# Feed-forward: down operands on ScalarE's DMA queue, low parts over two weight slots, token sums ahead of the norm's root

## The chip, the core and the metric

The kernel runs on one core of one Trainium2 chip. The metric is device time in microseconds (us), the median of several runs. A TensorE is called PE below, VectorE DVE, ScalarE ACT, GpSimd POOL, SyncE SP; PEld is TensorE's weight load. A DMA is issued by an engine's instruction queue (SPq is SP's) and lands later.

## What is computed

One step of a two-layer decoder for 1024 prompt tokens and 64 sample tokens, with the same weights for both. Layer 0 mixes dilated window attention with a state-space layer, layer 1 is windowed attention with sinks. Only the feed-forward part of each layer is touched here:

```python
x = x + rmsnorm(mix, prm['g_post_mix'][i])
hf = rmsnorm(x, prm['g_pre_ffn'][i])
f = jnp.square(jax.nn.relu(hf @ prm['w_ff1'][i])) @ prm['w_ff2'][i]
x = x + rmsnorm(f, prm['g_post_ffn'][i])
```

`hf` is 1088 tokens by 1024 features, `w_ff1` is 1024 x 4096, `w_ff2` is 4096 x 1024, all float32.

## The kernel before

Features lie on partitions, tokens on columns (1092 with padding; HALF = 544, QUARTER = 272). A float32 operand is split into a high part (a cast to fp32r) and a low part (the operand less its high part), and a product is three matmuls: high weight by high operand, low by high, high by low. ACT makes the high parts of the activations (`op_highs`, L1916; `highs_of_t`, L1886), DVE the low parts (`op_lows`, L2666; `lows_of_t`, L2625), POOL both parts of the weights (`split_products`, L798, L799, L816 to L822) into a ring `w_ring`.

Most of the feed-forward uses seven products for a 2 x 2 block product (`PRODUCTS`, M1, M2, M6, M5, M7, M3, M4 in this order), each of 24 matmuls (L1385). This needs sums of weights (POOL, L816 to L822) and sums of operands. Weights come in 32 slots per layer: slots 0 and 1 are plain, 2 to 15 are fast up slots (`up_fast`), 16 to 31 fast down slots, two to a block (`down_block`, eight blocks).

The head. The residual and the norm end with the norm's root: ACT takes logarithms of three chunks of the sums of squares (`log_of_sums`), then one exponential (`inverse_root`), and DVE waits for it at the end of `residual` (`inverse`, L2122). PE meanwhile runs slot 0 and slot 1. DVE then scales slot 0's results (L2612), mixes them (`mixtures(0)`), and makes 16 token sums (`raw_t`, L2618): 12 in one row, 4 after the low parts TQ2L. Four of the inputs are copies scaled by ACT (L1895), made after the root; they overwrite `XA`, so ACT first waits (`x_out`) for the three stores of `x_keep` (L636). `taken` (L2631) evicts slot 1's four quarters; PE's M1 of slot 2 waits for two of them, M2 for the third, M5 for the fourth; M7 waits for ACT's second copy (L1929), which stands behind a square that waits for DVE's first sum of slot 2 (L2674, L2676).

The up slots. Each slot's hidden tile is squared by ACT, mixed by DVE (`mixtures`, L2604 to L2607) and stored by SP to the DRAM tensor `hid` (`store_hid`, three DMAs). The two buffers are `TMP` (even slots) and half of `XA` (odd slots). SP also issues the weight loads (`feed_ff`) and batches of DRAM to DRAM copies for the caches (`copy_batch`: two DMAs of a batch in layer 0, five in layer 1 with part 0, two with part 1).

The down blocks. A block's seven operands (544 KB each) are loaded from `hid` by SP (`load_hid`, L686) into two raw buffers, the halves of `TMP`. A load into a buffer waits (`op_made`) until the low part two operands before it is made. ACT makes the high part as soon as the load has landed and the product of the block before that used the operand's place has ended (second slot of a block); DVE makes the low part behind its sum of that product. So all seven low parts of the next block fall into a block's second slot (`every`), and none into its first. DVE adds each product to `XA` (`accumulate`, L2719, L2723); PE's product j waits for the sum of product j - 2, as there are two halves of PSUM. For the first block the operands 0 to 3 are loaded and split during slot 15, before slot 15's results are mixed; slot 15's hid store comes later and is used by the last block.

SP's order around this: the feeds of slots 16 and 17, hid loads 0 to 5 of block 0 with a wait for a low part before each, feed 18, slot 15's store, load 6, and then for every block: loads 0 and 1, a feed, loads 2 to 6 with their waits. After block 1's loads SP issues one DMA of 4368 KB that brings the old `x` back (`XDL`, L727) and two batches of copies, then a loop of six blocks with a batch in each.

## Time and profile before

| | us |
|---|---|
| median of 3 runs | 3466.89 |
| lowest and highest | 3462.76, 3468.05 |
| profiled execution, its own time | 3472.45 |
| its span, first to last instruction | 3470.7 |

PE is busy for 3137.5 us (90% of the span), DVE 1810.9 (52%), ACT 1056.0 (30%), POOL 1590.9 (46%). The feed-forward's fast products run from 1191 to 1881 us in layer 0 (with slots 2 to 31) and from 2598 to 3308 us in layer 1. A busy PE is not PE at its peak: what matters here is the idle time before its instructions, who ended it, and the clock it was granted.

### The profile page before, as it was taken

Reading aid. Unit: us, or ns where it says so; the run is one execution under the profiler, and the core shown is the slowest. Engines: PE = TensorE matmul, PEld = TensorE weight load, DVE = VectorE, ACT = ScalarE, POOL = GpSimd, SP = SyncE. Lnnn points to the kernel's source line nnn. Section 1 sums busy time; section 2 is a strip of 40 time slices with the busy share of each in tenths; the row PEclk is TensorE's granted clock in tenths of the full one; section 3 lists DMA queues with packets and bytes.
Section 4 is the critical chain, followed back from the end, with each engine's and each line's share of the span. In section 5 each row is a group of like instructions: output and inputs, shape, how many; then the busy total and the mean of one; then the engine's idle time right before and its main releaser. Section 6 shows DMA issues by size and latency. Waiting matters only on the chain.

```text
span 3470.7 us, 57005 instructions
## 1 busy us (share of the span) xinstructions
PE 3137.5 (90%) x22561; PEld 2992.8 (86%) x22561; DVE 1810.9 (52%) x2207; ACT 1056.0 (30%) x2112; POOL 1590.9 (46%) x946
## 2 busy tenths in 40 slices
PE   5999999995799899989998999897988998799988
PEld 4998998983598799989998899787978997799978
DVE  7625013034644755566766551573375555576654
ACT  3107035062143422221113430692252222111151
POOL 2220220210011599978996222100237998799821
PEclk8999999987799999999999999997999999899999
DMA  2321320348621245557554021002124555644311
GB/s 102 111 85 45 119 88 23 125 149 317 276 93 54 102 171 200 193 177 255 179 182 148 25 101 37 30 0 85 37 99 166 200 197 191 219 138 143 118 37 64
DMA packets 137369, 440.97 MB, mean 127 GB/s; under 512 B 21049, under 2 KB 40697, under 8 KB 114041
## 3 DMA queue, kind: packets, MB, share of 16 engines
q1 hardware_dynamic: 137224, 438.97, 35.6%
q8 instruction: 100, 1.64, 0.2%
q14 instruction: 45, 0.36, 0.0%
HBM read 327.37 MB, written 169.98 MB: 143 GB/s over the span
## 4 chain that ended last, share of the span: by engine, by line
PE 66%; DVE 15%; DMA 7%; ACT 6%; issue 4%; SPq 1%; ACTq 0%; DVEq 0%
PE psum L1385 25%; PE psum L977 21%; PE psum L1002 7%; DMA tmp<-hid 4%; PE psum L915 3%; PE psum L1049 3%; DVE tq L2666 3%; PE psum L1074 2%; PE psum L949 2%; DVE xa L2723 1%; DMA v_sb<-in_v_seen 1%; PE psum L1060 1%; DVE xa L2618 1%; DVE rs L2042 1%; ACT pr L1588 1%
## 5 line engine op out<-in xcount | busy, mean ns | idle before, releaser
L791 POOL CAST w_hi<-w_raw 128x2048 fp32r<-128x2048 f32 x49 | 99.6, 2033 | 1596.1 <-PE psum L977 965.6
L1385 PE MATMUL psum<-tq,w_ring 128*128 128x272 f32 x5088 | 664.4, 291 | 64.5 <-DVE xa L2723 34.5
L1385 PEld LDWEIGHTS psum<-tq,w_ring 128*128 128x128 f32 x5088 | 653.0, 190 | 70.0 <-DVE xa L2723 38.0
L1385 PE MATMUL psum<-h_lo,w_ring 128*128 128x272 f32 x3200 | 491.3, 291 | 16.3 <-DVE xa L2723 12.5
L799 POOL TENSOR_TENSOR w_ring<-w_raw,w_ring 128x1024 fp32r<-128x1024 f32 x240 | 467.5, 1948 | 19.2
L1385 PEld LDWEIGHTS psum<-h_lo,w_ring 128*128 128x128 f32 x3200 | 438.5, 191 | 22.7 <-DVE xa L2723 17.6
L2723 DVE TENSOR_TENSOR xa<-xa,psum 128x1088 f32<-128x1088 f32 x208 | 266.5, 1281 | 170.7 <-PE psum L1385 169.7
L2167 DVE TENSOR_TENSOR sm<-psum,mask 128x512 f32<-128x512 f32 (+1 forms) x160 | 94.4, 590 | 462.8 <-PE psum L1049 458.5
L1385 PE MATMUL psum<-h_hi,w_ring 128*128 128x272 f32 x1792 | 303.5, 292 | 30.2 <-ACT xa L1933 16.1
L977 PE MATMUL psum<-h_hi,w_hi 128*128 128x364 f32 x1392 | 309.3, 331 | 5.5 <-DVE h_lo L2032 5.5
L798 POOL CAST w_ring<-w_raw 128x1024 fp32r<-128x1024 f32 x240 | 262.5, 1094 | 109.3 <-PE psum L1385 78.8
L1385 PEld LDWEIGHTS psum<-h_hi,w_ring 128*128 128x128 f32 x1792 | 257.9, 192 | 31.6 <-ACT xa L1933 16.6
L977 PE MATMUL psum<-h_lo,w_hi 128*128 128x364 f32 x1104 | 245.4, 331 | 5.5 <-DVE h_hi L2072 5.5
L977 PEld LDWEIGHTS psum<-h_hi,w_hi 128*128 128x128 f32 x1392 | 244.3, 190 | 5.9 <-DVE h_lo L2032 5.7
L792 POOL TENSOR_TENSOR w_lo<-w_raw,w_hi 128x2048 fp32r<-128x2048 f32 x49 | 235.8, 4812 | 3.9
L1916 ACT ACTIVATE tq<-tmp 128x1088 fp32r<-128x1088 f32 x64 | 71.4, 1115 | 467.8 <-PE psum L1385 277.0
L1002 PE MATMUL psum<-w_hi,h_hi 128*128 128x256 f32 x648 | 185.5, 286 | 20.9 <-DVE h_lo L2032 19.2
L977 PEld LDWEIGHTS psum<-h_lo,w_hi 128*128 128x128 f32 x1104 | 192.5, 189 | 6.2 <-DVE h_hi L2072 5.8
L977 PE MATMUL psum<-h_hi,w_lo 128*128 128x364 f32 x864 | 191.7, 330 | 0.0
L1002 PE MATMUL psum<-w_hi,h_lo 128*128 128x256 f32 x648 | 184.2, 284 | 0.0
L2666 DVE TENSOR_TENSOR tq<-tmp,tq 128x1088 fp32r<-128x1088 f32 x64 | 129.7, 2028 | 71.9 <-ACT tq L1916 71.8
L1002 PE MATMUL psum<-w_lo,h_hi 128*128 128x256 f32 x576 | 163.7, 284 | 0.0
(365 smaller groups left out, 5902.2 us busy)
## 6 DMA issues: line engine op xcount, KB each, us to landing
w_raw<-in_wall SPq DMA_DIRECT2D x109, 1024.0 KB, 5.0
tmp<-hid SPq DMA_DIRECT2D x112, 544.0 KB, 3.8
kt_sb<-in_kt_seen SPq DMA_DIRECT2D x8, 2304.0 KB, 11.7
hid<-tmp SPq DMA_DIRECT2D x16, 1088.0 KB, 4.2
hid<-rs SPq DMA_DIRECT2D x32, 544.0 KB, 5.1
hid<-xa SPq DMA_DIRECT2D x16, 1088.0 KB, 4.2
va<-in_v_seen SPq DMA_DIRECT2D x8, 1152.0 KB, 12.8
v_sb<-in_v_seen SPq DMA_DIRECT2D x8, 1152.0 KB, 13.9
```

Of the source, the lines that this page charges most:

```text
L791: step(pool.tensor_copy(high[:, 0:n], raw[:, 0:n]))
L792: pool.tensor_tensor(low[:, 0:n], raw[:, 0:n], high[:, 0:n].bitcast(F32), ALU.subtract).then_inc(split, 1)
L798: step(pool.tensor_copy(hi, src))
L799: return pool.tensor_tensor(lo, src, hi.bitcast(F32), ALU.subtract)
L915: mm = pe.matmul(UNIT[m][:, c, :], w[:, kc, m * P:m * P + P], x[:, kc, c * CH:(c + 1) * CH], start=kc == 0 and w is WH and x is XH, stop=k ...
L977: mm = pe.matmul(UNIT[s][:, c, :], w[:, kc, cols], x[:, kc, c * CH:(c + 1) * CH], start=first, stop=last)
L1002: mm = pe.matmul(psum[:, 3 * s + c, 0:256], x[:, kc], w[:, kc, :], start=kc == 0 and x is XH and w is WH, stop=kc == KC - 1 and x is XL)
L1049: mm = pe.matmul(psum[:, k % 2, hh * 256:hh * 256 + nk * P], staged[:, h, :], K[:, kt], start=True, stop=True)
L1385: mm = pe.matmul(psum[:, bank + 2 * m + c, 0:QUARTER], w[:, kc, m * P:m * P + P], x[:, kc, c * QUARTER:(c + 1) * QUARTER], start=fresh and ...
L2167: dve.tensor_tensor(out, psum[:, k % 2, :].rearrange("p (h c) -> p h c", h=2)[:, :, 0:nk * P], m.unsqueeze(1).broadcast_to([P, 2, nk * P]) ...
L2666: dve.tensor_tensor(DOWN_FLAT[j][1], HID_RAW[j % 2], DOWN_FLAT[j][0].bitcast(F32), ALU.subtract).then_inc(op_made, 1)
L2723: ins = dve.tensor_tensor(out, out, src, ALU.subtract if name in ("M5", "M3") else ALU.add)
```

## The change

- The loads of down operands move from SP's program to ACT's (`act.dma_start`), between ACT's own instructions. Each waits there for what it waited for on SP (a low part that frees the buffer, the stores of `hid`).
- Raw buffers: five places with a semaphore each instead of two. Block 0 uses two free quarters of `XA` and the halves of `TMP`; later blocks use the halves of `TMP` and, for operand 6, `rs2`. Block 0's loads 0 and 1 are issued in slot 14, loads 2 to 5 in slot 15 after three of its four squares.
- DVE's low parts of the next block: operands 0 to 4 behind the sums 0, 1, 2, 4 and 5 of a block's second slot, operands 5 and 6 behind the sums 1 and 3 of the next block's first slot. In slot 15 low parts 2 and 3 come after its last eviction and before the first down sum, and its mixtures behind the third down sum.
- The head: ACT's four scaled copies, with the wait for `x_keep`'s stores, move ahead of the last logarithm; DVE makes the first eight token sums before it waits for the root; the mixtures of slot 0 move behind the low parts TQ2L; the fourth quarter of slot 1 is evicted after the low parts TQ3L.
- SP: `copy_batch(6, 0)` moves ahead of slot 14's store, `copy_batch(7, 0)` behind the loop; the 4368 KB load becomes eight of 546 KB, two before the loop and one in each turn; the feeds no longer stand behind waits for low parts.

The diff touches no line of PE's or POOL's program.

```diff
-        HID_RAW = [TMP[:, b, 0:PADS] for b in range(2)]
+        HID_RAW = [TMP[:, b, 0:PADS].rearrange("p (s n) -> p s n", s=2) for b in range(2)] \
+            + [rs2[:, 0:PADS].rearrange("p (s n) -> p s n", s=2), XA[:, 4:6, first], XA[:, 6:8, first]]
+        def raw_at(j, first_block):
+
+            return (3, 4, 0, 1, 3, 4, 0)[j] if first_block else (0, 1, 0, 1, 0, 1, 2)[j]
...
-                def load_hid(b, j):
-
-                    src = hid[bass.ds(b * 2, 2), :, HID_AT[PRODUCTS[j]], :].rearrange("s p n -> p s n")
-                    sp.dma_start(HID_RAW[j % 2].rearrange("p (s n) -> p s n", s=2), src).then_inc(hid_in[j % 2], 16)
...
                 feed_ff(16, 0)
+                copy_batch(6, 0)
                 store_hid(14, 0)
                 feed_ff(17, 1)
-                sp.wait_ge(hid_out[0], houts[0].at)
-                sp.wait_ge(hid_out[1], houts[1].at)
-                load_hid(0, 0)
-                load_hid(0, 1)
-                for j in range(2, 6):
-                    sp.wait_ge(op_made, ops.at + j - 1)
-                    load_hid(0, j)
                 feed_ff(18, 0)
                 store_hid(15, 1)
-                sp.wait_ge(op_made, ops.at + 5)
-                load_hid(0, 6)
-                sp.wait_ge(hid_out[1], houts[1].at)
-
-                def block_loads(b, u):
-
-                    sp.wait_ge(op_made, ops.add(7))
-                    load_hid(b, 0)
-                    load_hid(b, 1)
-                    feed_ff(u, 1)
-                    for j in range(2, 7):
-                        sp.wait_ge(op_made, ops.at + j - 1)
-                        load_hid(b, j)
-
-                block_loads(1, 19)
-                sp.dma_start(XDL, x_keep).then_inc(x_in, 16)
-                copy_batch(6, 0)
+
+                def load_old(m):
+
+                    sp.dma_start(XDL[:, bass.ds(m, 1), :], x_keep[:, bass.ds(m, 1), :]).then_inc(x_in, 16)
+
+                load_old(6)
+                load_old(7)
+                feed_ff(19, 1)
+                with turns(sp, 6, {wmd: 10, stored: n_copies[1]}) as i:
+                    feed_ff(i * 2 + 20, 0)
+                    load_old(i)
+                    copy_batch(i, 1)
+                    feed_ff(i * 2 + 21, 1)
                 copy_batch(7, 0)
-                with turns(sp, 6, {wmd: 10, ops: 7, stored: n_copies[1]}) as i:
-                    feed_ff(i * 2 + 20, 0)
-                    block_loads(i + 2, i * 2 + 21)
                 copy_batch(6, 1)
                 copy_batch(7, 1)
...
                 log_of_sums(1)
+                act.wait_ge(sq_made, squ.at)
+                act.wait_ge(x_out, X_OUT[layer])
+                for k in range(4):
+                    act.activation(XA[:, k, second], XA[:, k, second], ACT.Copy, scale=G[:, layer, 2, k:k + 1]).then_inc(b12_made, 1)
                 log_of_sums(2)
...
                     act.wait_ge(ready, n)
-                act.wait_ge(x_out, X_OUT[layer])
-                for k in range(4):
-                    act.activation(XA[:, k, second], XA[:, k, second], ACT.Copy, scale=G[:, layer, 2, k:k + 1]).then_inc(b12_made, 1)
...
-                def op_highs(js):
+                def load_hid(b, j, first_block=False):
+
+                    at = raw_at(j, first_block)
+                    src = hid[bass.ds(b * 2, 2), :, HID_AT[PRODUCTS[j]], :].rearrange("s p n -> p s n")
+                    act.dma_start(HID_RAW[at], src).then_inc(hid_in[at], 16)
+
+                def op_highs(js, first_block=True):
 
                     for j in js:
-                        act.wait_ge(hid_in[j % 2], hin[j % 2].add(16))
-                        act.activation(DOWN_FLAT[j][0], HID_RAW[j % 2], ACT.Copy).then_inc(op_high, 1)
-
-                def up_fast(par, first_slot=False, last_slot=False):
+                        at = raw_at(j, first_block)
+                        act.wait_ge(hid_in[at], hin[at].add(16))
+                        act.activation(halved(DOWN_FLAT[j][0]), HID_RAW[at], ACT.Copy).then_inc(op_high, 1)
+
+                def up_fast(par, first_slot=False, last_slot=False, fetch=False):
...
                     act.activation(quarters(Y[0][0]), pair(bank), ACT.Copy).then_inc(up_copied, 1)
+                    if fetch:
+                        act.wait_ge(tq_made, 16 * layer + 16)
+                        load_hid(0, 0, True)
+                        load_hid(0, 1, True)
...
-                    if last_slot:
-                        op_highs((2, 3))
                     squared(Y[1][1], relu_made, rel.add())
                     squared(Y[0][1], relu_made, rel.add())
+                    if last_slot:
+                        act.wait_ge(hid_out[0], hout[0].add(48))
+                        load_hid(0, 2, True)
+                        load_hid(0, 3, True)
+                        for j in (4, 5):
+                            act.wait_ge(op_made, ops.at + j - 3)
+                            load_hid(0, j, True)
+                        op_highs((2, 3))
                     squared(Y[1][0], up_added, upa.add(4))
                     prd.add(7)
...
-                up_fast(0)
+                up_fast(0, fetch=True)
                 up_fast(1, last_slot=True)
-                hout[0].add(48)
                 act.wait_ge(prod, prd.at)
-                op_highs((4, 5, 6))
-
-                def next_highs():
+                op_highs((4, 5))
+                act.wait_ge(op_made, ops.at + 3)
+                load_hid(0, 6, True)
+                op_highs((6,))
+                load_hid(1, 6)
+                act.wait_ge(op_made, ops.at + 4)
+                act.wait_ge(hid_out[1], hout[1].add(48))
+                load_hid(1, 1)
+                act.wait_ge(op_made, ops.add(7))
+                load_hid(1, 0)
+
+                def next_highs(b, after=True):
 
                     for j in range(7):
                         act.wait_ge(prod, prd.at + 7 + j + 1)
-                        op_highs((j,))
+                        op_highs((j,), False)
+                        if j < 4:
+                            act.wait_ge(op_made, ops.at + j + 1)
+                            load_hid(b, j + 2)
+                        elif j == 4 and after:
+                            act.wait_ge(op_made, ops.at + 5)
+                            load_hid(b + 1, 0)
+                    if after:
+                        act.wait_ge(op_made, ops.at + 6)
+                        load_hid(b + 1, 1)
+                        act.wait_ge(op_made, ops.at + 7)
+                        load_hid(b + 1, 6)
+                    ops.add(7)
                     prd.add(14)
 
-                with turns(act, 7, {prd: 14, hin[0]: 64, hin[1]: 48}):
-                    next_highs()
+                with turns(act, 6, {prd: 14, ops: 7, hin[0]: 48, hin[1]: 48, hin[2]: 16}) as i:
+                    next_highs(i + 1)
+                next_highs(7, False)
...
-                dve.wait_ge(x_in, xin.add(16))
+                dve.wait_ge(x_in, xin.add(16 if X is XD else 128))
...
-                inverse()
...
-                for m in range(2):
-                    u.wait(dve, m == 1)
-                    dve.scalar_tensor_tensor(chunked(TMP[:, m, :]), UNIT[m], 0.0, chunked(rs2), ALU.max, ALU.mult).then_inc(free[m], 1)
-                    u.free[m].add()
-                mixtures(0, squares=2)
...
-                    for i, j, bank in ((1, 1, 6), (0, 0, 0), (0, 1, 2), (1, 0, 4))[n:n + 2]:
+                    for i, j, bank in ((1, 1, 6), (0, 0, 0), (0, 1, 2), (1, 0, 4))[n:n + (1 if n > 1 else 2)]:
...
                     raw_t(XA[:, k, second], XA[:, 4 + k, second], 4 + k, 0, XA[:, k, second], ALU.subtract)
+                inverse()
+                for m in range(2):
+                    u.wait(dve, m == 1)
+                    dve.scalar_tensor_tensor(chunked(TMP[:, m, :]), UNIT[m], 0.0, chunked(rs2), ALU.max, ALU.mult).then_inc(free[m], 1)
+                    u.free[m].add()
+
                 for k in range(4):
                     dve.wait_ge(tq_raw, raws.at - 3)
                     raw_t(XA[:, 4 + k, second], XA[:, 4 + k, second], 4 + k, 0, XA[:, k, first], ALU.add)
                 lows_of_t(TQ2L, XA[:, 4:8, second], TQ2H)
+                mixtures(0, squares=2)
...
                 lows_of_t(TQ3L, XA[:, 0:4, second], TQ3H)
+                taken(3)
                 lows_of_t(TQ4L, XA[:, 4:8, first], TQ4H)
...
-                def op_lows(js):
+                def op_lows(js, first_block=True):
 
                     for j in js:
                         dve.wait_ge(op_high, oph.add())
-                        dve.tensor_tensor(DOWN_FLAT[j][1], HID_RAW[j % 2], DOWN_FLAT[j][0].bitcast(F32), ALU.subtract).then_inc(op_made, 1)
+                        dve.tensor_tensor(halved(DOWN_FLAT[j][1]), HID_RAW[raw_at(j, first_block)], halved(DOWN_FLAT[j][0]).bitcast(F32),
+                                          ALU.subtract).then_inc(op_made, 1)
...
-                    if last_slot:
-                        op_lows((2, 3))
                     dve.wait_ge(prod, prd.at + 6)
                     add(0, 1, 4, ALU.subtract)
                     dve.wait_ge(prod, prd.add(7))
                     dve.scalar_tensor_tensor(quarters(Y[1][0]), psum[:, bank:bank + 2, 0:QUARTER], 0.0, quarters(rs2[:, first]), ALU.max, ALU.mult)\
                         .then_inc(up_added, 1)
                     upa.add()
-                    stored(1 - par)
-                    mixtures(par)
+                    if last_slot:
+                        op_lows((2, 3))
+                    else:
+                        stored(1 - par)
+                        mixtures(par)
...
-                def next_low(j):
-                    return {j: lambda: op_lows((j,))}
-
-                op_lows((4,))
-                accumulate(0, True, {0: lambda: op_lows((5,)), 1: lambda: op_lows((6,))})
-                every = {j: (lambda j=j: op_lows((j,))) for j in range(7)}
-                accumulate(1, True, every)
+                def lows_behind(at, first_block=False):
+
+                    return {n: (lambda j=j: op_lows((j,), first_block)) for n, j in at.items()}
+
+                def last_mixtures():
+
+                    stored(0)
+                    mixtures(1)
+                    hout[1].add(48)
+
+                accumulate(0, True, {**lows_behind({0: 4, 1: 5, 3: 6}, True), 2: last_mixtures})
                 dve.wait_ge(hid_out[1], hout[1].at)
+                here, next_slot = {1: 5, 3: 6}, {0: 0, 1: 1, 2: 2, 4: 3, 5: 4}
+                accumulate(1, True, lows_behind(next_slot))
                 step(dve.memset(rs[:, :], 0.0))
                 with turns(dve, 6, {prd: 14, acc: 14, oph: 7}):
-                    accumulate(0, False)
-                    accumulate(1, False, every)
-                accumulate(0, False)
+                    accumulate(0, False, lows_behind(here))
+                    accumulate(1, False, lows_behind(next_slot))
+                accumulate(0, False, lows_behind(here))
...
                 residual(layer, 3, XDL, GH, HH, False)
+                inverse()
```

## Rows read from the trace of the kernel before

**Rows 1.** The page, chain that ended last: shares of the span by engine.

```profile
PE 66%; DVE 15%; DMA 7%; ACT 6%; issue 4%; SPq 1%; ACTq 0%; DVEq 0%
```

**Rows 2.** Windows view: stretch, length, each engine's busy us, granted clock, DMA share, GB/s.

```profile
1613.66:1658.39 44.73, 42.96 (x336) 42.30 (x336) 31.39 (x22) 7.80 (x7) 41.24 (x29) 1.00 0.54 181
...
3007.20:3027.60 20.40, 5.34 (x23) 5.34 (x24) 7.88 (x5) 3.33 (x3) 10.09 (x6) 0.50 0.58 214
```

**Rows 3.** Timeline of PE, layer 0's head: start, length, instruction, [idle before, releaser].

```profile
1191.22 1.28 PE L1385 MATMUL psum<-h_hi,w_ring 128*128 128x272 f32 x4 [5.94 <-DVE xa L2631]
...
1212.23 4.58 PE L1385 MATMUL psum<-tq,w_ring 128*128 128x272 f32 x24 [5.98 <-ACT tmp L1929]
```

**Rows 4.** Timeline of DVE, the same stretch.

```profile
1163.32 2.50 DVE L2612 SCALAR_TENSOR_TENSOR tmp<-psum,sq 128x1092 f32<-128x1092 f32 x2 [12.32 <-ACT sq L1515]
...
1172.13 9.46 DVE L2618 SCALAR_TENSOR_TENSOR xa<-xa,param 128x544 f32<-128x544 f32 x12
...
1184.06 5.72 DVE L2618 SCALAR_TENSOR_TENSOR xa<-xa,param 128x544 f32<-128x544 f32 x4
...
1209.93 1.04 DVE L2676 SCALAR_TENSOR_TENSOR tmp<-tmp,sq 128x544 f32<-128x544 f32 x1
```

**Rows 5.** Timeline of ACT, the same stretch.

```profile
1160.29 0.57 ACT L1510 ACTIVATE sq<-psum,param 128x364 f32<-128x364 f32 x1 [7.56 <-PE psum L949]
...
1166.87 2.65 ACT L1895 ACTIVATE xa<-xa,param 128x544 f32<-128x544 f32 x4
```

**Rows 6.** Line view of L636, layer 0's last chunk: issue, and time to landing.

```profile
L636 SPq DMA_DIRECT2D x_keep<-xa x1: 513/513/513, 1149.7 to 1149.7; - x1
...
DMA to landing us min/median/max: 6.8/6.8/6.8
```

**Rows 7.** Timeline of PE and PEld, layer 0's turn from up to down.

```profile
1481.03 9.07 PEld L1385 LDWEIGHTS psum<-tq,w_ring 128*128 128x128 f32 x72
...
1497.93 1.28 PE L1385 MATMUL psum<-h_hi,w_ring 128*128 128x272 f32 x4 [7.61 <-ACT xa L1933]
...
1511.34 4.78 PE L1385 MATMUL psum<-tq,w_ring 128*128 128x272 f32 x24 [2.36 <-DVE xa L2691]
...
1528.57 10.77 PE L1385 MATMUL psum<-h_lo,w_ring 128*128 128x272 f32 x72 [2.40 <-DVE xa L2719]
```

**Rows 8.** Timeline of SP's queue and ACT, the same stretch.

```profile
1490.76 17.80 SPq L686 DMA_DIRECT2D tmp<-hid  x6
...
1494.86 1.11 ACT L1916 ACTIVATE tq<-tmp 128x1088 fp32r<-128x1088 f32 x1 [8.22 <-DMA tmp<-hid]
```

**Rows 9.** Timeline of PE, layer 1's turn.

```profile
2908.95 1.27 PE L1385 MATMUL psum<-h_hi,w_ring 128*128 128x272 f32 x4 [8.52 <-ACT xa L1933]
...
2932.38 7.66 PE L1385 MATMUL psum<-tq,w_ring 128*128 128x272 f32 x48 [8.01 <-DVE xa L2719]
```

**Rows 10.** Line view of L414, a weight tile behind layer 1's last up batch.

```profile
L414 SPq DMA_DIRECT2D w_raw<-in_wall x1: 5907/5907/5907, 2879.0 to 2879.0; - x1
...
DMA to landing us min/median/max: 16.8/16.8/16.8
```

**Rows 11.** Timeline of SP's queue, ACT and PE, layer 1's first down blocks.

```profile
2997.99 8.05 SPq L414 DMA_DIRECT2D w_raw<-in_wall  x1
...
3018.58 1.11 ACT L1916 ACTIVATE tq<-tmp 128x1088 fp32r<-128x1088 f32 x1 [43.12 <-DMA tmp<-hid]
...
3022.26 5.67 PE L1385 MATMUL psum<-tq,w_ring 128*128 128x272 f32 x24 [17.43 <-DVE xa L2723]
```

**Rows 12.** Line views of L2666 (low parts) and L2723 (sums): ns min/median/max.

```profile
L2666 DVE TENSOR_TENSOR tq<-tmp,tq x64: 1274/1742/3451, 1496.0 to 3254.3; 128x1088 fp32r<-128x1088 f32 x64
...
L2723 DVE TENSOR_TENSOR xa<-xa,psum x98: 1271/1286/1289, 1545.7 to 1869.0; 128x1088 f32<-128x1088 f32 x98
```

**Rows 13.** Tile view of hid, L686; its times to landing, 1640 to 1700.

```profile
L686 SPq DMA_DIRECT2D tmp<-hid x112: 367/373/1245, 1490.8 to 3259.0; - x112
...
DMA to landing us min/median/max: 3.7/3.8/8.0
```

More of the change, by code:

```diff
@@ L262, in build @@
             sem("up_copied"), sem("up_added"), sem("relu_made"), sem("hid_made"), sem("hid_mixed"))
-        hid_out, hid_in = (sem("hid_out0"), sem("hid_out1")), (sem("hid_in0"), sem("hid_in1"))
+        hid_out, hid_in = (sem("hid_out0"), sem("hid_out1")), tuple(sem(f"hid_in{k}") for k in range(5))
         op_high, op_made, acc_made = sem("op_high"), sem("op_made"), sem("acc_made")
@@ L275, in build, with halved @@
         TQ3 = tiles(tq3, KC)
+        def halved(ap):
+            return ap.rearrange("p (s n) -> p s n", s=2)
         def quarters(ap):
@@ L402, in _ @@
             xin, xout, xm = Count(x_in), Count(x_out), Count(x_made)
-            wmd, mixes, houts, ops, prods = Count(w_made), Count(hid_mixed), [Count(x) for x in hid_out], Count(op_made), Count(prod)
+            wmd, mixes, houts, prods = Count(w_made), Count(hid_mixed), [Count(x) for x in hid_out], Count(prod)
             fed = [0]
@@ L743, in _ @@
                 fed[0] = W_GATE[layer]
-                xin.add(16)
+                xin.add(128)
                 xm.add(24)
@@ L1501, in _ @@
             prd, upa, rel, acc = Count(prod), Count(up_added), Count(relu_made), Count(acc_made)
-            hout, hin = [Count(x) for x in hid_out], [Count(x) for x in hid_in]
+            hout, hin, ops = [Count(x) for x in hid_out], [Count(x) for x in hid_in], Count(op_made)
             def late(sem_, value):
@@ L2701, in _ @@
                 up_fast(1, last_slot=True)
-                hout[1].add(48)
                 def quad(hs, i, j):
```

3 lines of the change are left out of this document (removed).

## The prediction

> **What bounds the kernel now.** I read the chain of work first: PE carries 66% of it, the rest is what PE waits for [rows 1]. So I looked for the stretches where PE is not fed, in its order of time and its waits, and only in the feed-forward parts, which the diff touches. There a product is 24 matmuls; three in a row take 9.07 us, 3.02 us each [rows 7]. Against that pace four things cost time, twice each (two layers):
> - The head of the fast up slots. M1 of slot 2 waits 5.94 us for DVE's evictions, M7 waits 5.98 us for ACT's copy [rows 3]. Behind both is one DVE queue: DVE sits idle 12.32 us until the norm's root, then works nearly without pause from 1163.32 to 1210.97 [rows 4].
> - The turn from up to down. M3 of slot 15 waits 7.61 us for an ACT copy; ACT stood before a load of hid (8.22 us), which SP issued at 1490.76 [rows 7, 8]. From 1490.32 (1497.93 less 7.61) to 1539.34 (1528.57 plus 10.77) nine products run, worth 27.2 us: 21.8 us are lost.
> - The down blocks. A block of 14 products takes 44.73 us while weights load for 42.30: 2.43 us lost in each [rows 2]. In the second slot DVE alternates a sum (1.29 us) and a low part (up to 3.45) [rows 12]. Its busy 31.39 less 14 sums leaves 1.9 per low part: 7 x 3.2 = 22.4 against PE's 21.1.
> - One wait of 17.43 us in layer 1. SP was held 8.05 us issuing a weight load, hid loads came behind it, ACT waited 43.12 us for them [rows 11].
>
> After waits like these PE's granted clock is 0.50, the lower of its two levels: 24 matmuls took 4.78 and 5.67 us instead of 3.02 [rows 2, 7, 11].
>
> **The change, part by part.**
>
> Token sums ahead of the root. Eight of DVE's twelve token sums move into the idle stretch: 8 x 9.46/12 = 6.3 us [rows 4]. They need ACT's four scaled copies (2.65 us) [rows 5], which need the x_keep store: issued 1149.7, landed 6.8 later, 1156.5 [rows 6]. The copies end at 1159.1; ACT's last logarithm starts at 1160.29 [rows 5], so what is queued behind the moved wait (logarithm, root, all of DVE) is late only if the store lands over 1.2 us later. The sums may not cost 0.79 us: while GpSimd splits slot 2, such steps took 5.72/4 = 1.43 [rows 4]. Then they end at 1168.6 instead of 1163.5, 5.3 us past the root. The mixtures, moved behind, leave that contention in turn. I take 6 per layer of the 6.3 (range 1 to 9.5: the upper end if the mixtures run free and DVE's short idle before them closes too). The fourth quarter is now evicted after the TQ3 lows, and ACT's squares stand before its first copy, so M6 may wait some 2 us; M7's later wait covers that. I take layer 1 as layer 0. **Two layers: 12 us (2 to 19).**
>
> A rule of the Trainium skill bears on this ("SBUF — State Buffer", Who interferes with whom): a DVE instruction with two SBUF inputs and a GpSimd instruction that reads SBUF take turns for whole instructions. The 0.79 and 1.43 agree. By it alone all eight sums would pay 1.43 and the part would give 1 per layer, the lower end above.
>
> The turn, layer 0. Loads 0 and 1 are issued a slot earlier, into free halves of xa; ACT has no DMA to stand behind, so M3 and M4 end at 1490.3 + 6.0 = 1496.4, down's M1 and M2 at 1502.4. M6 needs low part 2 and the first sum, which now stands behind low parts 2 and 3. ACT gets to loads 2 to 5 at some 1495.5, M3's end at 1493.4 plus two short steps on DVE and ACT; issue 0.4, landing 3.8 to 5 [rows 13] gives 1500.5; high part 1.11 [rows 8], two low parts of 1.74 (median), sum 1.29: 1506.4. M6 waits 4 us and loses 1.5 to the clock. Then slot 15's mixtures (four steps of 0.79 to 1.43) stand before the fourth sum: M3 waits some 2. Lost: 7.5 in place of 21.8. **14 us (9 to 17).**
>
> The turn, layer 1. The same, but copy_batch(6, 0) is now issued ahead of slot 14's store, and loads 2 and 3 overwrite what that store reads. One batch already held SP for 5.91 us, and the weight tile behind it landed 16.8 us after issue [rows 10]. A second batch, without the tile (three quarters of that, an estimate), puts about 12 us more in front of the store. ACT waits there, and with it M6, some 12 longer. Layer 1's waits of 8.52 and 8.01 [rows 9] become one. **2 us (-4 to 14).**
>
> Blocks. Five low parts now fall in the second slot (7 x 1.29 + 5 x 1.9 = 18.5 us) and two in the first (12.8), both under 21.1. What remains is a chain: low 0, load 2 landing 3.8 later [rows 13], high 2 (1.1), low 2, then the fourth sum. From the slot's start: low 0 at 6.3, load 2 landed 10.1, high 2 (behind ACT's issue of load 3) 11.3, low 2 13.2, sum 14.5; PE wants it at 15.1. It just fits; a contended low part (3.45) breaks it by about 1. GpSimd was busy 41.24 of 44.73 [rows 2], so it needs 42 to 43 itself, with a lead of half a slot. I take a period of 43.0, 1.7 us less, for seven blocks: 12 us per layer. The trace has no DMA issued by ACT: I take SP's 0.4 us, its nearest row [rows 13]; SP's longest, 1.2, would put 0.8 before high 2 and cost about 1 us per block; the other end is nothing, as ACT is busy 7.8 of 44.7 [rows 2]. At the loop's end copy_batch(7, 0) joins two others beside the last block's loads: minus 2. **Layer 0: 10 us (3 to 14).** In layer 1 the 17.43 and its slow matmuls (5.67 - 3.02) go as well, 20 us: the 4.4 MB XDL load is cut in eight, the batches are moved, and SP no longer stands between ACT and hid. **30 us (20 to 34).** What is next in that place is the ordinary block.
>
> Costed at nothing: load_old (its pieces land long before the residual, which waits for all eight), wider views of the same elements, three more semaphores, feeds of weights (now free of op_made, and GpSimd had them in time). Cover gone, a late feed would cost its landing, 5 us.
>
> **Sum.** 12 + 14 + 2 + 10 + 30 = 68 us. The profiled execution took 3472.45, so 3404 there; it is 5.6 above the median of the runs shown, 3466.89, so I forecast 3466.89 - 68 = 3399.
>
> **Rivals.**
> - GpSimd becomes the bound: low parts and splits take turns all through the block, the period stays near 44 (0.7 gained: 14 us less over 14 blocks), and the head gets 2 instead of 12. Gain 44, 3423. For it: 41.24 of 44.73 busy. Against: its lead, and the number of low parts is unchanged. 0.13.
> - A queue of its own gives nothing: hid loads land as late beside copies as behind them. Layer 1's 20 us stay, and the turn in layer 0 gives half: 68 - 20 - 7 = 41, 3426. For it: the DMA engines' share there is 0.58 already [rows 2]. Against: there SP itself was held. 0.10. The Trainium skill says so ("DMA: Bandwidth & Descriptors", Issuing engines are not separate DMA queues): issuing from several engines saves the sequencer's time only. No run here shows ACT's queue.
> - The backlog in layer 1's turn doesn't reach the store: 12 us more, 3387. 0.17.
> - Slower: loads on ACT's queue land late in every block. Loads 2 and 4 are in one chain, so lateness counts twice. To eat 68 us in 14 blocks takes 4.9 us each, a landing at 6.7 instead of 3.8. Beyond that the kernel is slower: at 8.0, the worst of the steady stretch [rows 13], by some 14 x 2 x 1.3 = 36 us, 3503. The median 3.8 speaks against it. 0.04.
> - It doesn't do what it says: waits re-form elsewhere, within 0.2%. 0.02.
>
> **How the numbers follow.** The forecast has 0.54 and its own range 3385 to 3413. To hold 8 in 10 the range takes in the case above it (3387, spread down to 3373) and the two at 3423 and 3426: 3373 to 3428. Faster by over 0.2% (about what a measurement of this kernel can tell from no change): 0.54 + 0.13 + 0.10 + 0.17 = 0.94; same 0.02; slower 0.04.
>
> **What would show it.** Right: DVE's token sums start near 1157 and M7 of slot 2 some 6 us earlier; no wait for the ACT copy in slot 15, one wait of 4 us before M6 in layer 0 and a long one in layer 1; block periods of 43.0; no 17 us wait in layer 1; ACT's loads landing in about 4 us. Wrong: the root later than its sums allow, loads on ACT's queue at 6 us or more, periods above 44, or GpSimd's splits among PE's releasers.

## The result, and the profile after

| | before | after |
|---|---|---|
| median, us | 3467.30 | 3428.78 |
| lowest and highest of 4 runs | 3462.76, 3468.05 | 3428.43, 3438.41 |
| span of the profiled execution | 3470.7 | 3427.3 |

The ratio is 0.9898, interval 0.9879 to 0.9918: 38.5 us less, where 68 were forecast. The range ended at 3428. Set beside the prediction's steps, from the starts of the rows of both traces (head: from PE's first matmul of the norm's sums of squares to M7 of slot 2; turn: on through the up slots to the end of slot 16; blocks: on to the last down product; end: on to the first matmul behind it):

| us after less before | forecast | layer 0 | layer 1 | both |
|---|---|---|---|---|
| head | -12 | +0.7 | -1.1 | -0.4 |
| turn | -14 and -2 | -10.1 | -2.8 | -12.9 |
| blocks | -10 and -30 | -10.4 | -38.1 | -48.5 |
| end | 0 | +3.8 | +12.8 | +16.6 |
| sum | -68 | -16.0 | -29.2 | -45.2 |

The spans differ by 43.4. So the turns and blocks came out in all within 5.4 us of their terms. The head gave nothing, and something was paid at the end that stood in no term. The chain that ended last says where to look: GpSimd (POOL) has a tenth of it, and had no share in the one of before [rows 1]:

```profile
PE 62%; DVE 11%; POOL 10%; ACT 6%; DMA 5%; issue 4%; SPq 1%; ACTq 0%; DVEq 0%; POOLq 0%
```

**The head.** The timelines of PE and DVE in layer 0 (start, length, instruction, count, idle time before and its releaser), to be set beside [rows 3, 4]:

```profile
1171.78 0.57 PE L1396 MATMUL psum<-h_hi,w_hi 128*128 128x272 f32 x1 [5.53 <-DVE tmp L2666]
...
1212.97 1.27 PE L1376 MATMUL psum<-tq,w_ring 128*128 128x272 f32 x4 [9.24 <-ACT tmp L1932]
...
1156.52 12.70 DVE L2640 SCALAR_TENSOR_TENSOR xa<-xa,param 128x544 f32<-128x544 f32 x8 [6.50 <-ACT xa L1865]
1169.14 2.48 DVE L2666 SCALAR_TENSOR_TENSOR tmp<-psum,sq 128x1092 f32<-128x1092 f32 x2
...
1195.96 6.80 DVE L2647 TENSOR_TENSOR h_lo<-xa,h_hi 128x544 fp32r<-128x544 f32 x4 [3.49 <-ACT h_hi L1881]
1202.68 2.88 DVE L2632 TENSOR_TENSOR rs<-xa 128x544 f32<-128x544 f32 x1
```

The eight sums do start near 1157 as foretold, but take 12.70 us, 1.59 each. Behind them stand slot 0's two evictions, and PE's second quarter of slot 1 waits for these: 5.53 us that [rows 3] don't have, since there the evictions came first. M1's wait [rows 3] is gone, M7's has grown from 5.98 to 9.24, and M7 starts where it did.

**The turn and the blocks.** PE's timeline in the two turns, SP's queue before the second, and the windows view over the first two rows of PE (its granted clock stands before the last two numbers), to be set beside [rows 7, 9, 10]:

```profile
1506.43 7.79 PE L1376 MATMUL psum<-tq,w_ring 128*128 128x272 f32 x48 [3.06 <-DVE xa L2750]
...
1521.01 5.33 PE L1376 MATMUL psum<-h_lo,w_ring 128*128 128x272 f32 x22 [3.79 <-DVE xa L2752]
...
2909.76 7.75 PE L1376 MATMUL psum<-tq,w_ring 128*128 128x272 f32 x48 [11.84 <-DVE xa L2750]
...
2877.53 6.89 SPq L687 DMA_DIRECT2D hid<-tmp  x1
2884.47 3.32 SPq L690 DMA_DIRECT2D hid<-rs  x1
...
1506.43:1514.22 7.79, 7.79 (x50) 7.79 (x51) 6.43 (x5) 1.18 (x2) 7.65 (x4) 0.78 0.76 277
1521.01:1526.34 5.33, 5.33 (x23) 5.33 (x24) 2.68 (x2) 0.00 (x0) 2.54 (x2) 0.50 1.02 350
```

The waits for the ACT copy in slot 15 are gone, and so is layer 1's 17.43 us [rows 11]. Windows over an ordinary block and the one with the copies beside it (stretch, length, busy us of PE, PEld, DVE, ACT and POOL, granted clock, DMA share, GB/s), to be set beside [rows 2]. A block is counted here from its predecessor's last DVE sum to its own, so that its window is not just its own 336 matmuls:

```profile
1682.46:1724.94 42.48, 42.48 (x341) 42.48 (x340) 29.50 (x23) 7.70 (x7) 40.90 (x28) 1.00 0.60 204
...
1767.46:1819.10 51.64, 46.12 (x350) 45.68 (x348) 30.70 (x23) 7.69 (x7) 49.68 (x35) 0.93 0.75 271
```

This ordinary block is PE's own work: busy in all 42.48 us. Layer 0's block 6 is not. PE's timeline there, ACT's, and the tile view of hid from 1790 to 1825, with the times to landing of four loads:

```profile
1812.57 5.35 PE L1376 MATMUL psum<-tq,w_ring 128*128 128x272 f32 x24 [4.34 <-DVE xa L2754]
1820.43 10.83 PE L1376 MATMUL psum<-tq,w_ring 128*128 128x272 f32 x72 [2.51 <-DVE xa L2754]
...
1808.08 1.11 ACT L1915 ACTIVATE tq<-tmp 128x1088 fp32r<-128x1088 f32 x1 [9.59 <-DMA tmp<-hid]
...
DMA to landing us min/median/max: 3.7/11.5/16.0
```

Six copies were issued by SP beside these loads. The load issued before them landed in 3.7 us, the other three in 11.4 to 16.0, against a median of 3.8 in [rows 13]. ACT waits for them, DVE's low parts wait for ACT, its sums stand behind the low parts, and PE's two waits are for these sums.

**The end.** The timelines of POOL, SP's queue and PE in layer 1, after:

```profile
3240.55 1.30 POOL L790 TENSOR_TENSOR w_ring<-w_raw,w_ring 128x512 fp32r<-128x512 f32 x1
3249.40 2.02 POOL L782 CAST side_hi<-w_raw 128x2184 fp32r<-128x2184 f32 x1 [7.55 <-DMA w_raw<-in_wall]
...
3259.26 5.43 POOL L783 TENSOR_TENSOR w_lo<-w_raw,w_hi 128x2048 fp32r<-128x2048 f32 x1
...
3241.88 23.34 SPq L425 DMA_DIRECT2D w_raw<-in_wall  x3
...
3264.94 1.25 PE L968 MATMUL psum<-side_hi,w_hi 128*128 128x364 f32 x3 [14.18 <-POOL w_lo L783]
```

And of the kernel before, POOL's timeline at the same place, with its waits from 3040 to 3285 (us in total, times, longest):

```profile
3284.16 1.30 POOL L799 TENSOR_TENSOR w_ring<-w_raw,w_ring 128x512 fp32r<-128x512 f32 x1
3293.00 2.01 POOL L791 CAST side_hi<-w_raw 128x2184 fp32r<-128x2184 f32 x1 [7.55 <-DMA w_raw<-in_wall]
...
POOL w_ring L798 <- PE psum L1385: 10.5, 11, 1.0
```

GpSimd stood idle 7.55 us for the next weights before the change too. But then it had split slot 31 at 3285.46, 22.8 us before PE's last down product ended (3308.27), and the four splits that follow were over in time. In every down slot it waited about 1 us for PE: a spare of 2 us per block. After the change the waits view shows not one wait of GpSimd from 2985 to 3245: it works without pause and falls behind. It is done at 3241.85, 8.9 us before PE (3250.76). This lead, the time from GpSimd's last split to PE's end, has shrunk by 14 us.

PE's shorter blocks are only part of that. They are 2.3 us shorter, little more than the spare. But GpSimd's own work has grown too: the last splits of two blocks are now 43.6 to 44.9 us apart without a wait, where 44.7 less the spare, some 42.8, had been enough. GpSimd's splits of one form and DVE's low parts of one kind show it, in ordinary blocks of layer 1 before (first and third row) and after (lines view: count, busy us, mean ns, idle before):

```profile
L799 POOL TENSOR_TENSOR w_ring<-w_raw,w_ring 128x1024 fp32r<-128x1024 f32 x17 | 40.7, 2397 | 1.4
L790 POOL TENSOR_TENSOR w_ring<-w_raw,w_ring 128x1024 fp32r<-128x1024 f32 x20 | 53.7, 2687 | 1.6
L2666 DVE TENSOR_TENSOR tq<-tmp,tq 128x1088 fp32r<-128x1088 f32 x16 | 33.4, 2090 | 5.9 <-ACT tq L1916 5.9
L2696 DVE TENSOR_TENSOR tq<-tmp,tq 128x1088 fp32r<-128x1088 f32 x20 | 33.3, 1665 | 6.0 <-ACT tq L1915 5.8
```

The split takes 0.3 us more, the low part 0.4 less: part of what DVE paid in a block, GpSimd now pays. By these periods the six blocks took some 3 us of the lead through PE and some 7 through GpSimd (estimates); the rest is the last block, which had been slow for PE before the change. The chain that ended last leaves PE at 2987 and runs through GpSimd's splits and their last load to 3265: in layer 1 what PE gains in the blocks is borrowed from the lead.

SP waits for slot 31's last split before it issues either load, so idle time and splits now lie behind PE: 14.18 us. In layer 0 the wait is 5.16: block 6, slow for PE, let GpSimd catch up.

### The profile page after: what moved, and what is told of

Read it like the earlier page. It is cut to its first block, busy times and chain, and to the rows that moved or that the text cites. A ratio compares the mean times of both kernels' runs of the same rounds, so it can differ in the third digit from the quotient of the medians.

```text
span 3427.3 us, 57041 instructions
## 1 busy us (share of the span) xinstructions
PE 3122.5 (91%) x22561; PEld 2987.8 (87%) x22561; DVE 1802.9 (53%) x2207; ACT 1054.2 (31%) x2112; POOL 1598.6 (47%) x946
## 4 chain that ended last, share of the span: by engine, by line
PE 62%; DVE 11%; POOL 10%; ACT 6%; DMA 5%; issue 4%; SPq 1%; ACTq 0%; DVEq 0%; POOLq 0%
PE psum L968 21%; PE psum L1376 21%; PE psum L993 7%; POOL w_ring L790 5%; PE psum L1040 3%; POOL w_ring L789 3%; PE psum L1065 2%; PE psum L906 2%; DMA tmp<-hid 1%; DMA v_sb<-in_v_seen 1%; PE psum L1396 1%; PE psum L1051 1%; ACT pr L1579 1%; DVE tq L2696 1%; PE psum L940 1%
## 5 line engine op out<-in xcount | busy, mean ns | idle before, releaser
L1376 PEld LDWEIGHTS psum<-tq,w_ring 128*128 128x128 f32 x5088 | 652.4, 191 | 44.7 <-ACT tmp L1932 18.9
L790 POOL TENSOR_TENSOR w_ring<-w_raw,w_ring 128x1024 fp32r<-128x1024 f32 x240 | 489.9, 2041 | 19.2
L1376 PEld LDWEIGHTS psum<-h_lo,w_ring 128*128 128x128 f32 x3200 | 435.4, 190 | 12.8 <-POOL w_ring L790 6.0
L1537 ACT ACTIVATE xa<-psum 128x1092 f32 (+1 forms) x36 | 39.0, 1083 | 397.5 <-PE psum L968 397.5
```

Source lines behind the costliest of these rows:

```text
L790: return pool.tensor_tensor(lo, src, hi.bitcast(F32), ALU.subtract)
L1376: mm = pe.matmul(psum[:, bank + 2 * m + c, 0:QUARTER], w[:, kc, m * P:m * P + P], x[:, kc, c * QUARTER:(c + 1) * QUARTER], start=fresh and ...
```

## The experiments

Executions of one kernel differ by some 0.3% and more, so each kernel is read by a stage time too: from PE's first matmul of the norm's sums of squares to its first one behind the down products, both layers added. Each kernel has one profile, and the changed kernel's two differ by 4.3 in it, so a difference under some 5 us is not read as one.

| kernel | stage, us | median, us | ratio to before, interval |
|---|---|---|---|
| before | 1549.2 | 3467 to 3473 | |
| after | 1504.1 | 3428.78 | 0.9898, 0.9879 to 0.9918 |
| after again (e10) | 1508.4 | 3427.83 | 0.9859, 0.9832 to 0.9886 |
| e1 head put back | 1508.0 | 3438.98 | 0.9906, 0.9890 to 0.9923 |
| e2 evictions early | 1508.9 | 3431.34 | 0.9887, 0.9870 to 0.9903 |
| e9 GpSimd held | 1509.5 | 3428.55 | 0.9863, 0.9838 to 0.9889 |
| e5 ACT's copies first | 1491.8 | 3416.29 | 0.9843, 0.9827 to 0.9859 |
| e3 last loads swapped | 1498.8 | 3428.80 | 0.9887, 0.9870 to 0.9904 |
| e4 less for GpSimd | 1507.6 | 3435.46 | 0.9903, 0.9887 to 0.9920 |
| e6 batch 6 late | 1509.9 | 3432.57 | 0.9889, 0.9864 to 0.9914 |
| e7 e3, batches behind | 1492.3 | 3414.98 | 0.9839, 0.9823 to 0.9855 |
| e8 e3, e5, e6 and e7 | 1474.4 | 3399.35 | 0.9803, 0.9782 to 0.9823 |

### The head: e1, e2, e9, e5

Theory: the head's edits gave nothing, because the evictions moved behind the sums stop PE, and because DVE's one queue beside GpSimd sets M7. Rival: the head gained its 12 us and they were lost elsewhere. e1 puts the head back:

```diff
                 log_of_sums(1)
-                act.wait_ge(sq_made, squ.at)
-                act.wait_ge(x_out, X_OUT[layer])
...
+                inverse()
+                for m in range(2):
+                    u.wait(dve, m == 1)
...
+                mixtures(0, squares=2)
                 for k in range(4):
                     dve.wait_ge(b12_made, 4 * layer + k + 1)
...
-                taken(3)
                 lows_of_t(TQ4L, XA[:, 4:8, first], TQ4H)
```

> The changed kernel with the head put back: ACT's four scaled copies behind the norm's root, DVE's root, evictions of slot 0 and mixtures ahead of all token sums, slot 1's fourth quarter evicted with the third. Theory (the head's moves gave nothing, since the evictions of slot 0, moved behind the sums, made PE wait 5.5 us before slot 1's second quarter, and what follows hangs on PE): within 3 us of the changed kernel's 3428.8, with PE's waits of before back (about 5.9 before M1, 6.0 before M7 of slot 2) and none before slot 1's second quarter. Rival (the head did gain its 12 us, and 30 to 40 us were lost elsewhere): 3441.

The stage is 1508.0 against 1504.1 and 1508.4 with the new head. M7 starts 95.8 and 94.0 us after the first statistics matmul in the two layers, with the new head 95.0 and 96.0. By its median alone, 10 us higher, the rival's 3441 would have been the nearer; but in that profile layer 0's norm begins 9 us later, before anything that was edited. By the stage the rival falls: the head is worth nothing either way.

e2 keeps the new head and moves the root and the evictions ahead of the second four sums:

```diff
                     raw_t(XA[:, k, first], XA[:, k, first], k, 0, XA[:, k, second], ALU.subtract)
-                for k in range(4):
-                    dve.wait_ge(tq_raw, raws.at - 3)
-                    raw_t(XA[:, k, second], XA[:, 4 + k, second], 4 + k, 0, XA[:, k, second], ALU.subtract)
                 inverse()
                 for m in range(2):
...
+                for k in range(4):
+                    dve.wait_ge(tq_raw, raws.at - 3)
+                    raw_t(XA[:, k, second], XA[:, 4 + k, second], 4 + k, 0, XA[:, k, second], ALU.subtract)
```

> The changed kernel with the root's wait and the two evictions of slot 0 between the first four and the second four of the eight token sums. Theory (the missed wait is PE's for these evictions): 5.53 and 5.79 us before slot 1's second quarter go to under 0.5, M1 of slot 2 starts 5 us earlier, M7's wait stays 9 to 10; two layers give 10 us, 3418. Rival (DVE's queue beside GpSimd's splits sets M7 whatever PE does): M7 stays where it is, its wait grows from 9.2 to 14.7, 3428.

PE's timeline of e2, layer 0 (M2, M6 and M7 of slot 2):

```profile
1193.20 1.27 PE L1376 MATMUL psum<-h_hi,w_ring 128*128 128x272 f32 x4 [4.07 <-DVE xa L2653]
1199.14 6.30 PE L1376 MATMUL psum<-tq,w_ring 128*128 128x272 f32 x48 [0.42 <-ACT tmp L1923]
1214.89 1.50 PE L1376 MATMUL psum<-tq,w_ring 128*128 128x272 f32 x5 [9.45 <-ACT tmp L1932]
```

The 5.53 us are gone and M1 starts 5.5 us earlier, but with 0.62 before M1 the waits in front of M7 add up to 14.6 us, and M7 stands at 97.1 and 96.2. Half of the theory fell here: the missed wait is real, and worth nothing, since DVE's queue behind it is the longer way.

e9 asks whether GpSimd is why DVE is slow there:

```diff
                 pool.wait_ge(arrived.sem, arrived.add(16))
+                if u == UP_PLAIN:
+                    pool.wait_ge(tq_raw, 16 * layer + 8)
```

> The changed kernel with GpSimd's splits of slot 2 held until the eight token sums are made. The sums then run alone: 0.78 us each instead of 1.59, over by about 1163, and PE's 5.5 us before slot 1's second quarter goes. Theory (what DVE pays beside GpSimd is not saved by moving a step out of GpSimd's way or into it, the splits then lie beside other steps of DVE's one queue, which sets M7): M7 of slot 2 starts within 2 us of the changed kernel's, its wait grows from 9.2 to about 14; total 3427 to 3433. Rival (the sums' 6.6 us beside GpSimd were what ate the head's 12): M7 starts 5 to 6 us earlier in each layer, 3418.

DVE's timeline of e9, layer 0, and PE's M7:

```profile
1153.05 5.66 DVE L2642 SCALAR_TENSOR_TENSOR xa<-xa,param 128x544 f32<-128x544 f32 x8 [6.37 <-ACT xa L1867]
...
1161.38 6.83 DVE L2642 SCALAR_TENSOR_TENSOR xa<-xa,param 128x544 f32<-128x544 f32 x4
1168.13 5.65 DVE L2649 TENSOR_TENSOR tq<-xa,tq 128x544 fp32r<-128x544 f32 x4
1173.70 1.81 DVE L2634 TENSOR_TENSOR rs<-tmp 128x544 f32<-128x544 f32 x1
...
1210.28 1.96 PE L1378 MATMUL psum<-tq,w_ring 128*128 128x272 f32 x7 [9.14 <-ACT tmp L1934]
```

Alone, the eight sums take 5.66 us instead of 12.70. The four sums behind them then take 6.83 (3.89 in the changed kernel, where the splits are nearly over), the low parts TQ2L 5.65 (2.62), the first mixture 1.81 (0.72): the 7.0 us saved are paid again as 7.1. M7 stands at 96.5 and 96.4. What DVE pays beside GpSimd is here moved, not saved.

e5 leaves DVE alone and takes M7 out of its queue's way:

```diff
-                    squared(Y[0][0], relu_made, rel.add())
                     act.wait_ge(prod, prd.at + 3)
                     act.activation(quarters(Y[0][1]), pair(bank), ACT.Copy).then_inc(up_copied, 1)
...
                     act.activation(quarters(Y[1][1]), pair(4), ACT.Copy, scale=-1.0).then_inc(up_copied, 1)
+                    squared(Y[0][0], relu_made, rel.add())
```

> The changed kernel with ACT's three copies of an up slot's partial sums ahead of its first square (before, the second and third copy stood behind that square, which waits for DVE). Theory (M7 of slot 2 waits 9.24 us in both layers only because ACT's second copy stands behind a square that waits for the end of DVE's queue, and what PE really needs from DVE there comes with M4): no wait before M7, one of 2 to 4 us before M4 instead; 6 us per layer, 12 in all, near 3417 against a changed kernel at 3429. Rival (DVE's queue is the bound of the head, M4 is late by the whole amount): 9 us before M4 and at most 2 us gained, 3427.

PE's timeline of e5, layer 0; M4 of slot 2:

```profile
1212.31 0.76 PE L1376 MATMUL psum<-h_hi,w_ring 128*128 128x272 f32 x4 [2.77 <-DVE tmp L2705]
```

M7's wait is gone, M4 waits 2.77 instead, the stage is 12 to 17 us shorter. So DVE's queue set M7 only by way of ACT: ACT's second copy stood behind a square that waits for DVE.

### The end: e3, e4

e3 swaps the last two loads; the one that now comes first needs only slot 30's splits and slot 31's first product:

```diff
-                sp.wait_ge(w_made, wmd.add(10))
-                load_slot(w_raw1, 2048, W_PLE[layer] + 1, raw1_in)
+                sp.wait_ge(w_made, wmd.add(5))
                 sp.wait_ge(prod, prods.at + N_DOWN - 6)
                 load_slot(w_raw, SLOT, W_PLE[layer], raw_in)
+                sp.wait_ge(w_made, wmd.add(5))
+                load_slot(w_raw1, 2048, W_PLE[layer] + 1, raw1_in)
```

> The changed kernel with the two weight loads behind the last down slot in the other order: the one that needs only slot 30's weights split and slot 31's first product done is issued first, not behind the wait for slot 31's last split. Theory (at the end GpSimd stands idle 7.7 and 7.6 us for that load, and PE for GpSimd): the idle time goes, PE's wait at the end falls from 14.18 to 6 or 7 us in layer 1 and from 5.16 to 1.4 in layer 0; 11 us less, 3418. Rival (GpSimd would wait there for the last low part or the last products anyway): waits at the end as they are, 3428.

POOL and PE of e3, layer 1:

```profile
3238.29 1.30 POOL L791 TENSOR_TENSOR w_ring<-w_raw,w_ring 128x512 fp32r<-128x512 f32 x1
3239.53 3.08 POOL L783 CAST side_hi<-w_raw 128x2184 fp32r<-128x2184 f32 x1
...
3251.07 4.70 PE L1377 MATMUL psum<-h_lo,w_ring 128*128 128x272 f32 x24 [2.44 <-DVE xa L2755]
3257.16 0.77 PE L969 MATMUL psum<-side_hi,w_hi 128*128 128x364 f32 x3 [1.38 <-DVE xa L2755]
```

GpSimd's idle time and PE's wait for it are gone, more fully than expected: 14.18 to 1.38, 5.16 to 2.05. The splits now run beside the last block's sums, which gives back 2 to 4 us there (block 7: 44.7 and 44.9 us instead of 42.3 and 40.8). Net 5 to 10 of the 11 expected in the stage; the timed runs alone don't show it.

e4 leaves out GpSimd's low half of M4's weights in the down slots (the result lacks that term) and keeps the order of the loads:

```diff
-                split_part(q[3], 512, "M4").then_inc(w_made, 1)
+                if u < UP_SLOTS:
+                    split_part(q[3], 512, "M4").then_inc(w_made, 1)
+                else:
+                    pool.tensor_copy(w_ring[:, W_AT["M4"][0]:W_AT["M4"][0] + 512], q[3]).then_inc(w_made, 1)
```

> The changed kernel without GpSimd's low half of the last weight product in each of the 16 down slots of a layer (PE then reads an old low half, so the result lacks that term): 1.30 us less for GpSimd per slot, 20.8 per layer. Theory (GpSimd, not PE, is the slowest engine of the shortened blocks and loses its lead of 22.8 us): the lead at slot 31's end is back near 22, the end waits fall from 5.16 and 14.18 to about 1.4 each, 16.6 us less; the blocks lose what small waits for weights they have, up to 0.5 us each; 3405 to 3412. Rival (the order of the last two loads makes the wait, whatever the lead): at most 5 us less, 3424.

Two blocks of e4 in layer 0, and PE at the end of its layer 1:

```profile
1683.93:1727.32 43.39, 42.96 (x339) 42.31 (x338) 31.05 (x22) 7.69 (x7) 38.69 (x27) 1.00 0.60 199
1770.73:1825.25 54.52, 47.59 (x356) 46.94 (x355) 32.21 (x21) 8.23 (x8) 39.10 (x28) 0.91 0.78 274
...
3270.15 1.11 PE L971 MATMUL psum<-side_hi,w_hi 128*128 128x364 f32 x3 [2.05 <-POOL w_lo L783]
```

The end waits are 2.03 and 2.05, with a lead of 22 us again: the lost lead is what let the order of the loads show, and either of the two, lead or order (e3), takes the wait away. But the kernel is no faster. An ordinary block takes 43.4 instead of about 42.5 although GpSimd has less to do (the low parts in `h_lo` from `tmp` took 2.4 us on average instead of 1.9, all low parts 2.0 instead of 1.8), block 6 took 54.5 and, in layer 1, 48.3 instead of 42.9. That the copies came earlier against PE, as SP no longer waits for GpSimd, fits the slow block 6; it was not tried by itself.

### The copies: e6, e7, and all together: e8

```diff
                 feed_ff(16, 0)
-                copy_batch(6, 0)
                 store_hid(14, 0)
...
                 feed_ff(19, 1)
+                copy_batch(6, 0)
```

> The changed kernel with copy_batch(6, 0) behind the feed of slot 19 instead of ahead of slot 14's store. Theory (in layer 1 the five copies hold SP and the DMA engines before that store, which lands 22 us after its first issue; ACT's loads and M6 wait for it): M6's wait in the turn of layer 1 falls from 11.84 to about 3 us, as in layer 0, and the 1.65 us wait for GpSimd goes; 8 to 10 us less there. The batch is then beside the first blocks of layer 1, where loads may land late and cost up to 5. In all 3420 to 3424. Rival (the wait is that of load 2 behind the low parts, whatever SP does): M6 waits 10 us or more, 3429.

PE of e6: M6 in the turn of layer 1, then layer 0's first down block and its block 6:

```profile
2909.15 6.28 PE L1376 MATMUL psum<-tq,w_ring 128*128 128x272 f32 x48 [1.83 <-DVE xa L2750]
...
1547.27 7.72 PE L1376 MATMUL psum<-h_lo,w_ring 128*128 128x272 f32 x48 [4.35 <-DVE xa L2752]
...
1814.37 8.88 PE L1376 MATMUL psum<-h_lo,w_ring 128*128 128x272 f32 x48 [7.64 <-DVE xa L2754]
...
1829.53 2.81 PE L1376 MATMUL psum<-tq,w_ring 128*128 128x272 f32 x14 [3.25 <-DVE xa L2754]
```

M6's wait fell from 11.84 to 1.83 as foretold, so the batch ahead of the store was its cause; the 1.67 for GpSimd stayed. Layer 1's stage is 6 to 8 us shorter, but layer 0's is 10 to 11 longer. The batch now lies beside loads of layer 0's first down blocks: one landed 9.1 us after issue, and PE has a new wait of 4.35, the price that was expected in layer 1. And beside the same six copies block 6 took 57.5 us instead of 51.6, with waits of 7.64 and 3.25 in place of 4.34 and 2.51; why more, when the batch that was moved is long through, was not settled. In the time nothing is left.

e7 is e3 with these copies moved (against e3):

```diff
-                copy_batch(7, 0)
-                copy_batch(6, 1)
-                copy_batch(7, 1)
...
                 load_slot(w_raw1, 2048, W_PLE[layer] + 1, raw1_in)
+                copy_batch(7, 0)
+                copy_batch(6, 1)
+                copy_batch(7, 1)
```

> The kernel of e3 (the last two weight loads in the other order) with the three batches of copies at the loop's end issued behind these two loads. Theory (in layer 0 these copies make ACT's loads land 11 to 16 us after issue, and block 6 takes 51.6 instead of 42.5): block 6 of layer 0 at 42.5, 9 us less; GpSimd then has 9 us less time there, and PE waits for it at the end some 4 us more; layer 1 within 2. In all 5 us less than e3, whose profile spans 3417.9. Rival (block 6 is slow from the batch inside the loop, two copies that are issued a slot earlier): 51 us again.

The window over layer 0's block 6 in e7:

```profile
1764.74:1807.60 42.86, 42.86 (x344) 42.86 (x343) 30.11 (x22) 7.70 (x7) 41.28 (x28) 1.00 0.60 204
```

It takes 42.86 us instead of 51.64, PE busy all through. The wait at the end is 7.79 and 7.77, and the stage 6.5 us below e3's.

> All four edits together: ACT's copies first, batch 6 late, the last two loads in the other order, the three batches behind them. If the theories of e3 and e5 to e7 all hold and don't cross: 6 + 12 + 7 + 5 = 30 us below the changed kernel, 3399. If GpSimd, whose lead shrinks with every us that PE gains, is the next bound: half of it, 3414.

3399.35, 29 us below the changed kernel's 3428. In the stage it is 30 to 34 below, and e5 (12 to 17), e3 (5 to 10) and e7 (6.5) make 24 to 33 of that, so no large part is lost where they meet. Batch 6 costs layer 0's block 6 nothing once the other copies are away, but is worth little: against e5 the first down block takes 56.8 us instead of 66.1 in layer 1, and 60.6 instead of 53.1 in layer 0, with the wait of 4.35 that e6 had there. Block 6 of e8, layer 0, and M4 of slot 2:

```profile
1767.75:1809.17 41.42, 41.42 (x333) 41.42 (x332) 30.50 (x22) 7.70 (x7) 39.84 (x27) 1.00 0.60 206
...
1213.56 0.76 PE L1377 MATMUL psum<-h_hi,w_ring 128*128 128x272 f32 x4 [2.77 <-DVE tmp L2706]
```

> The changed kernel itself, once more, as a measure for e1 to e9 on a chip on which the kernel before takes some 3470.5: 3432, at a ratio of 0.989; the profile's stages within 1 us of the first one's, but for the lead of GpSimd at the end, which may move by a few.

3427.83, at 0.9859 where 0.9898 had been measured: the two intervals barely meet. A comparison of two versions 5 us apart by their medians alone would say nothing here.

## Why the prediction was wrong, step by step

- **Head, 12 us forecast, nothing measured.** Two sentences failed. "The mixtures, moved behind, leave that contention in turn": nothing leaves it, as the step that then lies beside GpSimd's splits pays in its place (e9: 7.0 us saved, 7.1 paid). And "Then they end at 1168.6 instead of 1163.5, 5.3 us past the root" was seen (6.9 measured), but not asked of it who waits for what stands behind the sums. That was PE, in slot 1, an engine that the diff doesn't touch; its wait on the buffers of slot 0 stands in its program, in `up_plain`. e2 showed that this was not what set the time either: M7 hung on DVE's whole queue by way of ACT (e5). The sum of DVE's work to M7, with GpSimd's share, was the number to make; the idle stretch ahead of the root was not idle for the pair.
- The Trainium skill's rule ("SBUF — State Buffer", Who interferes with whom: a DVE instruction with two SBUF inputs contends with a GpSimd instruction that reads SBUF) was weighed and given the lower end. The trace agrees with it: 1.59 us a sum beside the splits, 0.71 alone (5.66 for eight, in e9). By it the part was to give 1 us per layer, and it gave 0.
- **Turn, 14 and 2 forecast, 10.1 and 2.8 measured.** Layer 0's waits were 3.06 and 3.79, near the 4 and 2 that were worked out. What was mis-sized is the clock: 48 matmuls took 7.79 us behind the first at a granted clock of 0.78, and 22 took 5.33 behind the second at 0.50, against 6.04 and 2.77 at the pace of [rows 7]; 4.3 us, where 1.5 was allowed. Layer 1 was right in cause: the batch of copies ahead of the store, shown by e6, though it held M6 10 us longer and not 12.
- **Blocks, 10 and 30 forecast, 10.4 and 38.1 measured.** The chain through low part 2 did fit: ordinary blocks took 41.3 to 43.4 against a forecast of 43.0, as loads landed in 3.8 and ACT's issues took 0.38. Layer 0's sum is right by luck, two errors that cancel: the copies at the loop's end cost 9 us in block 6, not 2 (e7), and the blocks gained that much more, as in layer 1: ordinary ones somewhat more than 1.7 each, and the last one 5 (48.1 us before, 43.0 after in layer 1, from its first matmul to its last).
- **End, costed at nothing, 16.6 us paid.** The sentence that failed is "GpSimd had them in time". It had, by a lead; the prediction wrote down that GpSimd needs 42 to 43 us for a block that PE would do in 43, and "a lead of half a slot", and didn't ask what the lead pays for. It paid for the 7.55 us of idle time and four splits at the end. Nor did GpSimd stay at 42 to 43: it took 43.6 to 44.9.
- The rival of GpSimd as the bound named the right engine, and its 44 us came out as GpSimd's own period in layer 1. PE's period fell to 42 or 43 all the same, at the cost of the lead, and the difference was paid at the end.
- The rival of a queue of its own that gives nothing is half borne out. Layer 1's wait went. But the change also cut the 4368 KB load in eight and took two batches of copies away from there, and no run parts the three: what ACT's queue gives by itself is not shown. Beside layer 0's six copies three of ACT's loads landed 11.4 to 16.0 us after issue. That is what the Trainium skill says ("DMA: Bandwidth & Descriptors", Issuing engines are not separate DMA queues): the issuer's time is saved, the engines are the same.

## What to carry to other kernels

Before a step is moved into an engine's idle time, list who waits for each step that it then stands ahead of, on engines that the diff doesn't touch too, and check what else is running in that stretch: an idle DVE beside a busy GpSimd is not free. When PE's period shrinks, subtract the gain from the lead of every engine that feeds it, don't take that engine's own period as fixed, and look at the end of the stage for what the lead was hiding. A bulk copy can cost nothing until it lies beside a load on the chain; moved there (e6, e7), it made the chain pay though the load had another queue.

## What the runs showed of the hardware

- A DVE sum of two SBUF operands, 128x544, took 0.71 us alone (e9) and 1.59 beside GpSimd's splits, and the loss moved with the splits: 7.0 us saved at one place, 7.1 paid at the next.
- Which of the two engines pays can change. With the low parts spread over two slots, a 128x1088 low part of DVE went from 2.09 to 1.67 us, and a 128x1024 split of GpSimd from 2.40 to 2.69.
- Less work for GpSimd made the ordinary block slower (43.4 against about 42.5, e4), so the number of splits alone doesn't set it. Why DVE's low parts are longer there was not settled.
- A load of 544 KB issued by ACT took 0.37 to 0.39 us of ACT's queue in the blocks. It landed in 3.8 us in the median, in up to 11.4 beside the loop's two copies, where PE didn't wait for it, and in up to 16.0 beside six, where PE did.
